# A hybrid attention and state-space block: a third result buffer, the state cast first, an opening by block, the last tile in halves, and the state operand by one VectorE product

**Profile.** How to read it: one execution, slowest core, us unless ns; L and a number is a source line. 1 busy time by engine, 2 the same in 40 slices (tenths; PEclk the granted TensorE clock), 3 DMA queues, 4 the chain that set the end, 5 groups by cost and what they waited for, 6 DMA issues and landing times.

```text
span 2670.8 us, 43641 instructions; the slowest of 8 cores (2646.3 to 2670.8 us)
## 1 busy us (share of the span) xinstructions
PE 2447.1 (92%) x14447; PEld 1328.4 (50%) x14668; DVE 1484.7 (56%) x1729; ACT 1229.0 (46%) x2682; POOL 846.2 (32%) x767
## 2 busy tenths in 40 slices
PE   4999999899899999999999988988989877999998
PEld 3765676566566544444444444433444433444443
DVE  3365465665675645866658577675866843111123
ACT  5422333333333364743357677776777766000001
POOL 1100000000000000100017777787767777233310
PEclk7999999999999999999999999999999989999999
DMA  9833434444434565444445747557565677765564
GB/s 218 203 57 67 79 63 94 98 80 94 98 80 90 102 119 102 97 96 79 83 84 118 151 94 148 131 135 134 116 149 119 139 135 169 193 143 113 110 171 136
DMA packets 141690, 312.76 MB, mean 117 GB/s; under 512 B 24352, under 2 KB 83744, under 8 KB 121376
## 3 DMA queue, kind: packets, MB, share of 16 engines
q0 software_dynamic: 25744, 155.46, 34.2%
q1 hardware_dynamic: 115728, 154.50, 20.6%
HBM read 420.27 MB, written 40.57 MB: 173 GB/s over the span
## 4 chain that ended last, share of the span: by engine, by line
PE 59%; DVE 10%; DMA 9%; ACT 9%; issue 8%; POOL 4%; SPq 1%; DVEq 0%; ACTq 0%; POOLq 0%; another core or an unknown queue 0%
PE ps L834 37%; PE ps L865 8%; PE ps L1142 4%; PE ps L1088 4%; DMA arena<-csd 3%; DVE arena L1629 2%; ACT arena L1384 2%; DMA Gd<-arena 2%; DMA arena<-x 2%; PE ps L985 1%; ACT arena L1215 1%; DMA arena<-Og 1%; DVE arena L1584 1%; POOL arena L1839 1%; ACT arena L1205 1%
## 5 line engine op out<-in xcount | busy, mean ns | idle before, releaser
L834 PE MATMUL ps<-xnT,wbf 128*128 128x512 bf16 x6980 | 1598.9, 385 | 18.5 <-issue 5.9
L834 PEld LDWEIGHTS ps<-xnT,wbf 128*128 128x128 bf16 x7168 | 701.0, 99 | 849.9 <-issue 62.3
L865 PE MATMUL ps<-wbf,xnT 128*128 128x256 bf16 x2880 | 326.0, 275 | 10.1 <-DVE xnT L1426 5.3
L1761 POOL DMA_DIRECT2D wbf<-wt x145 | 82.5, 569 | 743.0 <-PE ps L834 456.4
L865 PEld LDWEIGHTS ps<-wbf,xnT 128*128 128x128 bf16 x2880 | 302.9, 119 | 27.7 <-issue 12.1
L1629 DVE SCALAR_TENSOR_TENSOR arena<-arena,half 128x1024 f32<-128x1024 f32 x144 | 244.1, 1695 | 77.1 <-ACT arena L1333 66.1
L1172 ACT ACTIVATE arena<-arena 128x256 bf16<-128x256 f32 (+1 forms) x192 | 89.2, 465 | 277.6 <-DVE arena L1543 270.9
L1827 POOL TENSOR_TENSOR arena<-arena,cst_s 128x1024 f32<-128x1024 f32 x64 | 168.1, 2628 | 52.4 <-DMA arena<-csd 52.3
L1690 DVE TENSOR_TENSOR arena<-arena 128x1024 bf16<-128x1024 f32 x64 | 111.6, 1744 | 98.7 <-ACT arena L1384 98.7
L1629 DVE SCALAR_TENSOR_TENSOR arena<-arena,cst_s 128x1024 f32<-128x1024 f32 x120 | 154.2, 1285 | 19.3 <-ACT arena L1333 10.4
L1384 ACT ACTIVATE arena<-arena 128x128 f32<-128x128 f32 x512 | 155.9, 390 | 17.1 <-POOL arena L1827 17.1
(11 more groups left out here) (172 smaller groups left out, 2809.0 us busy)
## 6 DMA issues: line engine op xcount, KB each, us to landing
wbf<-wt POOLq DMA_DIRECT2D x136, 1024.0 KB, 10.0
arena<-csd SPq DMA_DIRECT2D x64, 512.0 KB, 6.3
arena<-x SPq DMA_DIRECT2D x16, 1024.0 KB, 13.6
arena<-ecd SPq DMA_DIRECT2D x128, 128.0 KB, 5.2
arena<-Og SPq DMA_DIRECT2D x32, 390.0 KB, 4.9
Og<-arena SPq DMA_DIRECT2D x64, 130.0 KB, 3.6
Gd<-arena SPq DMA_DIRECT2D x32, 256.0 KB, 6.4
arena<-Gd SPq DMA_DIRECT2D x32, 256.0 KB, 4.3
```

Of the source, the lines that this page charges most:

```text
L834: ins = PE.matmul(out=bank(b0 + tt), lhsT=wb[:, kc, ct * 128:(ct + 1) * 128], rhs=rhs(koff + kc, tt), start=(first and kc == 0), stop=(las ...
L865: ins = PE.matmul(out=oap, lhsT=m.xnT[:, kc, t0:t0 + d * 127 + 1:d], rhs=wb[:, kc, 0:256], start=(kc == 0), stop=(kc == KC - 1))
```

**Old kernel.**

| | us |
|---|---|
| median of three runs | 2677.52 (2675.63 to 2973.31) |
| the profiled execution | 2671.83, its slowest core's span 2670.8 |
| TensorE busy in the span | 2447.1 (92%), granted clock 0.967 |
| VectorE, ScalarE, GpSimd busy | 1484.7, 1229.0, 846.2 |
| TensorE busy, 0 to 60 us (clock 0.80, transfers 220 GB/s) | 22.75 |
| TensorE busy, 60 to 120 us (clock 0.97, 220 GB/s) | 55.34 |
| TensorE busy, 120 to 180 us (clock 1.00, 70 GB/s) | 56.45 |
| TensorE busy, 180 to 1400 us (clock 0.98) | 1164.61 |
| TensorE busy, 1400 to 2260 us (clock 0.95) | 759.16 |
| VectorE, ScalarE, GpSimd busy, 1400 to 2260 us | 576.93, 639.43, 641.54 |
| TensorE busy, 2260 to 2671 us (clock 0.98) | 388.83 |
| last matmul's end to the last store's issue | 2658.1 to 2666.3 |

**Task.**

```python
xn = rms_norm(h, norm_w); proj = xn @ w_in
q, k, v, z_attn, z_ssd, xbc, dt_raw, gate_logits = jnp.split(proj, split_idx, axis=-1)
attn = dilated_mixture_attention(rope(q), rope(k), v)          # 3 groups, (window, dilation) (128,1) (512,4) (2048,16)
y_attn = (attn * silu(z_attn)) @ w_attn_br
xs, B, C = split(silu(causal_depthwise_conv(xbc)))             # 64 heads of 64, 8 groups of 8 heads, state 128
for each chunk of 128 tokens:                                  # cs = cumulative sum of dt * a in the chunk
    y_diag = (C B^T * exp(cs_l - cs_s), causal) @ (xs * dt)
    y_off  = C @ state * exp(cs)
    state  = state * exp(cs_end) + B^T @ (xs * dt * exp(cs_end - cs))
y_ssd = rms_norm((y_diag + y_off + xs * d_skip) * silu(z_ssd)) @ w_ssd_br
h = h + (gate0 * y_attn + gate1 * y_ssd) @ w_out
out = rms_norm(h, final_norm_w)
```

**Modification.** It has five parts. The buffer t2, which holds an item's result from the skip product to the square, has three copies in place of two (the third lies where the half of wendT that the history needed has been). In an item, ScalarE casts the state before the next item's exponentials, not after them, and TensorE does the matmuls of y_diag before those of y_state. The state operand xdtd of an item is made by one VectorE product at the end of the item before, in place of eight ScalarE copies in that item's turn. In the opening, weight tile 0 is requested at once, and the first two slots are done one block of 128 tokens at a time ("zb"), each behind its x tile's transposes. At the end, the last output tile goes through in two halves of 1024 columns; the attention result is loaded in one go at item 58, and some weight buffers of the output projection lie elsewhere.

```diff
         self.S = carve(43040, [128, 8, 512], F32)
-        self.wendT = carve(59424, [128, 8, 128], F32)
+        self.wendT = [carve(59424 + i * 2048, [128, 8, 64], F32) for i in range(2)]
         self.q1T = carve(63520, [128, 8, 64], F32)
...
         self.t1 = carve(97056, [128, 4, 128], F32)
-        self.t2 = [carve(99104 + i * 2048, [128, 4, 128], F32) for i in range(2)]
+        self.t2 = [carve(o, [128, 4, 128], F32) for o in (99104, 101152, 59424)]
         self.gst = carve(103200, [128, NO], BF16)
...
...
         self.Wo_a = carve(32768, [128, 2, D], BF16)
-        self.Wo_b = carve(59424, [128, 5, D], BF16)
+        self.Wo_b = [carve(o, [128, D], BF16) for o in (57376, 61472, 65568, 71712, 75808)]
         self.g0s = [self.mT[:, 14 + i, :] for i in range(2)]
-        self.AT = carve(43040, [128, 8, NO], BF16)
-        self.Wo_m = carve(43040, [128, 4, D], BF16)
+        self.AT = carve(43040, [128, 7, NO], BF16)
+        self.AT7 = carve(69664, [128, NO], BF16)
+        self.Wo_m = carve(40960, [128, 4, D], BF16)
         self.rs_bc = carve(81920, [128, NO], F32)
...
...
     for i in range(1, 4):
-        seq += [("xs", i), ("xq", i + 1), ("xt", i)]
-    seq += [("slot", ("za", 0, 0)), ("xs", 4), ("xq", 5), ("xt", 4), ("xs", 5), ("xq", 6), ("xt", 5), ("ze", ("za", 0, 0)),
-            ("xs", 6), ("xq", 7), ("xt", 6), ("xs", 7), ("xt", 7), ("tables",)]
+        seq += [("xs", i), ("xq", i + 1), ("xt", i), ("zb", i - 1)]
+    seq += [("xs", 4), ("xq", 5), ("xt", 4), ("zb", 3), ("xs", 5), ("xq", 6), ("xt", 5), ("zb", 4), ("ze", ("za", 0, 0)),
+            ("xs", 6), ("xq", 7), ("xt", 6), ("zb", 5), ("xs", 7), ("xt", 7), ("zb", 6), ("zb", 7), ("tables",)]
     za = [("za", n, h) for n in range(4) for h in range(2)]
...
     for n in range(1, 8):
-        seq += [("slot", za[n])] + work[n] + [("ze", za[n])]
+        seq += ([("slot", za[n])] if n > 1 else []) + work[n] + [("ze", za[n])]
     k = step_slots(0)
...
...
                 SP.wait_ge(*ev.at("ATd", 3))
-                SP.dma_start(out=m.AT[:, 0:6, :], in_=m.ATd[0:768, :].rearrange("(k p) t -> p k t", p=128)).then_inc(*ev.sig("at_front_landed", "AT", 0, by=16))
-            if q == 63:
-                SP.wait_ge(*ev.at("S_bf", 63))
-                SP.dma_start(out=m.AT[:, 6:8, :], in_=m.ATd[768:1024, :].rearrange("(k p) t -> p k t", p=128)).then_inc(*ev.sig("at_back_landed", "AT", 1, by=16))
+                SP.dma_start(out=m.AT, in_=m.ATd[0:896, :].rearrange("(k p) t -> p k t", p=128)).then_inc(*ev.sig("at_front_landed", "AT", 0, by=16))
+                SP.dma_start(out=m.AT7, in_=m.ATd[896:1024, :]).then_inc(*ev.sig("at_back_landed", "AT", 1, by=16))
         elif e[0] == "slot" and e[1][0] == "gate":
...
...
     SP.dma_start(out=m.fnw_b, in_=m.fnw_d[:, :].rearrange("p (a b) -> p a b", a=4)).then_inc(*ev.sig("fnw_landed", "fnw", by=16))
-    for tb in range(8):
+    for tb in range(7):
         SP.wait_ge(*ev.at("o scaled", tb))
...
             xres_load(tb + 2)
+    for hf in range(2):
+        SP.wait_ge(*ev.at("o scaled last", hf))
+        SP.dma_start(out=m.out[896:1024, hf * 1024:(hf + 1) * 1024].rearrange("t (a b) -> t a b", a=2), in_=m.obuf[1][:, 2 * hf:2 * hf + 2, :],
+                     ).then_inc(*ev.sig("out_stored1", "out", 7 + hf, by=16))
     SP.wait_ge(*ev.at("out", 6))
-    SP.wait_ge(*ev.at("out", 7))
+    SP.wait_ge(*ev.at("out", 8))
 
...
...
     def attn(kc, tt):
-        return m.AT[:, kc, tt * 512:(tt + 1) * 512]
+        return (m.AT[:, kc, :] if kc < 7 else m.AT7)[:, tt * 512:(tt + 1) * 512]
 
...
             x_transpose(e[1])
+        elif e[0] == "zb":
+            i = e[1]
+            wb = tile(("za", 0))
+            PE.wait_ge(*ev.at("xnT", i))
+            oap = bank(2 * (i // 4) + (i % 4) // 2)[:, (i % 2) * 256:(i % 2) * 256 + 256]
+            for kc in range(KC):
+                ins = PE.matmul(out=oap, lhsT=m.xnT[:, kc, NO + i * 128:NO + (i + 1) * 128], rhs=wb[:, kc, 0:256], start=(kc == 0), stop=(kc == KC - 1))
+            if i % 4 == 3:
+                ins.then_inc(*ev.sig("projected", "proj", ("za", 0, i // 4)))
+                free[2 * (i // 4)] = free[2 * (i // 4) + 1] = ("za", 0, i // 4)
         elif e[0] == "dt":
...
...
                 free[7] = ("S", q)
-            PE.wait_ge(*ev.at("S_bf", q))
-            wait_bank(6)
-            for pr in range(4):
-                ins = PE.matmul(out=bank(6)[:, pr * 128:(pr + 1) * 128], lhsT=m.S_bf[q % 2][:, pr * 128:(pr + 1) * 128], rhs=m.CT[b][:, cs],
-                                start=True, stop=True)
-            ins.then_inc(*ev.sig("y_state", "O", q))
-            free[6] = ("t1", q)
             PE.wait_ge(*ev.at("MT", q))
...
...
             free[5] = ("t2", q)
+            PE.wait_ge(*ev.at("S_bf", q))
+            wait_bank(6)
+            for pr in range(4):
+                ins = PE.matmul(out=bank(6)[:, pr * 128:(pr + 1) * 128], lhsT=m.S_bf[q % 2][:, pr * 128:(pr + 1) * 128], rhs=m.CT[b][:, cs],
+                                start=True, stop=True)
+            ins.then_inc(*ev.sig("y_state", "O", q))
+            free[6] = ("t1", q)
 
...
...
         wait_bank(*range(b0, b0 + 4))
+        if tb == 7:
+            for hf in range(2):
+                for kc in range(KC):
+                    for n in (2 * hf, 2 * hf + 1):
+                        ins = PE.matmul(out=bank(b0 + n), lhsT=m.mT[:, kc, tb * 128:(tb + 1) * 128], rhs=m.wo(kc, n), start=(kc == 0), stop=(kc == KC - 1))
+                ins.then_inc(*ev.sig("projected", "proj", "o last", hf))
+            continue
         for kc in range(KC):
...
...
         A.wait_ge(*ev.at("act", ("x", g, 3)))
-        if q >= 2:
-            A.wait_ge(*ev.at("ysq", q - 2))
+        if q == 2:
+            A.wait_ge(*ev.at("tm", HS[-1]))
+        if q >= 3:
+            A.wait_ge(*ev.at("ysq", q - 3))
         for pr in range(4):
-            ins = A.activation(out=m.t2[q % 2][:, pr, :], in_=m.xact[g % 2][:, pr, cs], func=AF.Copy, scale=cst[:, C_DSK + 4 * g + pr:C_DSK + 4 * g + pr + 1])
+            ins = A.activation(out=m.t2[q % 3][:, pr, :], in_=m.xact[g % 2][:, pr, cs], func=AF.Copy, scale=cst[:, C_DSK + 4 * g + pr:C_DSK + 4 * g + pr + 1])
         ins.then_inc(*ev.sig("x_skip", "skip", q))
-
-    def x_dt_end(q):
-        g, c = q // 8, q % 8
-        A.wait_ge(*ev.at("tm", ("x", g, 3)))
-        A.wait_ge(*ev.at("wendT"))
-        if q >= 2:
-            A.wait_ge(*ev.at(*(("ST", q - 2) if (q - 2) % 8 < 7 else ("ST", q - 3))))
-        for j in range(8):
-            ins = A.activation(out=m.xdtd[q % 2][:, j * 64:(j + 1) * 64], in_=m.xs_tm[g % 2][:, c, j * 64:(j + 1) * 64], func=AF.Copy,
-                               scale=m.wendT[:, c, 64 + g * 8 + j:65 + g * 8 + j])
-        ins.then_inc(*ev.sig("x_dt_end", "xdtd", q))
 
...
...
         elif e[0] == "pre" and e[1] >= -1:
+            if e[1] >= 0:
+                state_cast(e[1])
             q = e[1] + 1
...
...
                 ins.then_inc(*ev.sig("decay_exp", "E", q))
-            if e[1] >= 0:
-                state_cast(e[1])
         elif e[0] == "item":
...
                 x_skip(e[1])
-            q = e[1] + 1
-            if 0 <= q < 64:
-                g, c = q // 8, q % 8
-                if c < 7:
-                    x_dt_end(q)
             if e[1] >= 1:
...
...
     A.activation(out=m.rs_bc, in_=m.rs_bc, func=AF.Exp, scale=-0.5).then_inc(*ev.sig("y_rs", "rs_bc"))
-    for tb in range(8):
+    for tb in range(7):
         ss2 = m.stat[:, 80 + tb:81 + tb]
...
         A.activation(out=m.obuf[tb % 2], in_=m.xres[tb % 2], func=AF.Square, accum_out=ss2).then_inc(*ev.sig("o_squared", "o squared", tb))
+    A.wait_ge(*ev.at("out", 5))
+    for hf in range(2):
+        A.wait_ge(*ev.at("res last", hf))
+        A.activation(out=m.obuf[1][:, 2 * hf:2 * hf + 2, :], in_=m.xres[1][:, 2 * hf:2 * hf + 2, :], func=AF.Square, accum_out=m.stat[:, 87 + hf:88 + hf]).then_inc(*ev.sig("o_squared", "o squared last", hf))
 
...
...
                         in1=nwT.unsqueeze(2).to_broadcast([128, KC, 128]), op=ALU.mult).then_inc(*ev.sig("x_normed", "xnT", i))
+
+    def x_dt_end(q):
+        g, c = q // 8, q % 8
+        V.wait_ge(*ev.at("tm", ("x", g, 3)))
+        V.wait_ge(*ev.at("wendT"))
+        if q >= 2:
+            V.wait_ge(*ev.at(*(("ST", q - 2) if (q - 2) % 8 < 7 else ("ST", q - 3))))
+        V.tensor_tensor(out=m.xdtd[q % 2].rearrange("p (j f) -> p j f", j=8), in0=m.xs_tm[g % 2][:, c, :].rearrange("p (j f) -> p j f", j=8),
+                        in1=m.wendT[1][:, c, g * 8:g * 8 + 8].unsqueeze(2).to_broadcast([128, 8, 64]), op=ALU.mult).then_inc(*ev.sig("x_dt_end", "xdtd", q))
 
...
...
                 V.tensor_tensor(out=m.MT[q % 2], in0=m.csrow[q % 2], in1=m.CBs[c // 4][:, c % 4, :].unsqueeze(1).to_broadcast([128, 8, 128]), op=ALU.mult).then_inc(*ev.sig("m_done", "MT", q))
+        elif e[0] == "item" and e[1] == -1:
+            x_dt_end(0)
         elif e[0] == "item" and e[1] >= 0:
...
...
```

(47 more changed lines are left out.)

**Predicted.** TensorE sets the pace, busy 2447 of 2671 us, so its idle time and slow clock could be won. The terms summed to minus 83, so 2594 us, taken as 2598 for what the estimates leave out; range 2566 to 2640.

**Outcome.** Run time went up by 0.64%.

The changed kernel takes 2692.49 us (median of 5 runs, 2687.48 to 2892.82), the kernel before 2677.52. The ratio of after to before is 1.0064, 95% interval 1.004 to 1.0088: slower by 0.6%. The prediction had 2598 us.

The account below looks back on a forecast made before the run.

Parts of the forecast that it names:

- VectorE pays about 0.7 us for each product, and is then about 70% busy: Chunk stretch: 56 products of 2.00 us leave ScalarE; VectorE pays about 0.7 us for each, at about 70% busy.
- The third buffer takes the ring through GpSimd out of ScalarE's path: Chunk items: ScalarE no longer waits for GpSimd's addition of the squares two items back; no separate size given.
- The cast goes ahead of 2.43 us of exponentials: Chunk items: ScalarE's state cast, for which TensorE waits 89.0 us in 34 waits, comes before eight exponentials of 2.43 us.
- Some 25 us of waiting remain, minus 62: Chunk stretch: of TensorE's 89.0 us wait for the state cast some 25 us should remain, so minus 62.
- Fewer dips of the granted clock, minus 9: TensorE's clock, 0.83 in a stretch with waits against 1.00 right behind one, dips less often: minus 9 us.
- The attention result loaded earlier, minus 7: TensorE's wait for the attention result: loading it earlier wins 7 of the 7.6 us.
- Opening by block, with the first weights requested at once, minus 4: Opening: early blocks fill TensorE's holes, 22.8 busy of 60 us, with transfers at 220 GB/s anyway: minus 4 us.
- Last tile in halves, minus 1.5: End: residual sum and square half as long behind the last matmul, less one GpSimd addition of 0.55: minus 1.5 us.
- the other side: Chunk items: exponentials, MT and y_diag wait for VectorE's state chain, projection banks come free later: 2700 us; slower 0.02.

**Why the prediction was wrong.**

The prediction was 2598 us, faster by 3%; the kernel took 2692.49, slower by 0.6%. The main cause is the load that the change put on VectorE in the chunk stretch (the 64 items among the projections, 1400 to 2260 us), where it shares its SBUF access with a GpSimd that is busy 631 of 865 us. With the state operand made on ScalarE again the kernel took 2662.01 us and the chunk stretch 831.9 us instead of 865.2; with an unread copy of the same product added on VectorE, for which nothing waits, it took 2695.68 us and the stretch 868.7. The 33 us follow the load and not the user of the result.

That load is not all of the miss. The stretch was to fall by 71 us and grew by 5.5, so 76.5 us are missing there. The load accounts for 33.3 of them. The other 43 are missing with the operand on ScalarE too, where TensorE still waits 70 us in the stretch. Outside it the opening came out 12 us worse than forecast, and it is the largest part of what the kernel lost against the one before (8.0 of the 11.8 us by which the five stretches grew in all).

- **VectorE pays about 0.7 us for each product, and is then about 70% busy.** This step failed, and it decides the outcome. The 0.68 us was read from additions that read PSUM. The product reads two SBUF operands and took 1.2 us on average: 0.68 when it started with GpSimd idle, 1.81 (median) when a GpSimd operation was under way. This is the lock on the shared port pair that the Trainium skill (SBUF — State Buffer, section "SBUF: two separate sides") describes, and the trace agrees with it. It could be read from the kernel before: there VectorE's decay of the state, as wide as the product and with both inputs in SBUF, took 0.68 us with GpSimd idle and 0.96 on average, and its taps 1.28 and 1.72. VectorE was busy 583 us of the stretch before and 681 after (68 and 79%). In sums of instruction durations it is 601 and 708 us, 66 of the rise the product and 38 the taps, which went to 2.03 us. Most of the taps' growth is not the product's doing: with the product on ScalarE they still take 1.98. VectorE works in program order, so it is late with all that it releases. TensorE waits for the state operand 39.2 us (mean of eight cores). ScalarE is busy 100 us less, but its tanh waits 116 us for the taps, where it waited 36 us before and waits 84 with the product on ScalarE, so a third of that relief was spent in waiting for VectorE.
- **The third buffer takes the ring through GpSimd out of ScalarE's path.** Right, but overvalued. The waits of the skip copies for GpSimd's sum of squares (75.7 us, mean of eight cores) are gone. With the product on ScalarE, three buffers against two are worth 14.7 us of the stretch. VectorE's instructions, the same ones, last 630 us in sum with three and 602 with two.
- **The cast goes ahead of 2.43 us of exponentials.** It does shorten the wait that I looked at: with the product on ScalarE the wait for the cast is 23.2 us, and 50.7 with the cast behind the exponentials. But the stretch is 831.9 us with it and 828.7 without: the wait only changed its name.
- **Some 25 us of waiting remain, minus 62.** This term failed by its size. I had reckoned the residual of one wait (25 us; the one for the cast measured 25.8 over the eight cores after the change) and took it for the residual of all. TensorE's waits in the stretch sum to 91.6 us, 81.5 before, and to 70.2 with the product on ScalarE.
- **Fewer dips of the granted clock, minus 9.** There were none fewer, as there was no less waiting: 77 us at the lower level (1.2 GHz) in the stretch, 75 before. Where the waits did shrink, with the product on ScalarE, it was 43 us. Half of the 32 us less is 16 us of work won, an estimate for a TensorE that is at work all through it; its busy time in the stretch fell by 12 us, from 775 to 763.
- **The attention result loaded earlier, minus 7.** That wait of 7.6 us is gone, but TensorE now stands 5.3 us for the gated state-space output a few microseconds later. The stretch from item 63 to the last matmul fell by 1.6 us.
- **Opening by block, with the first weights requested at once, minus 4.** Wrong in sign: plus 8.0 us. I had seen that transfers run at 220 GB/s through the opening, and did not draw the conclusion: a weight tile requested at once takes its time from the x tiles. ScalarE began on the second x tile at 21.0 us instead of 14.0 (medians of the eight cores), and all of the opening hangs on that chain. With the old opening put back, the first query projection began at 118.6 us again, and the kernel took 2681.83 us.
- **Last tile in halves, minus 1.5.** Right in direction; 3.1 us measured (13.1 to 10.0). The one GpSimd addition more, counted at 0.55 us, took 0.19.

The prediction had also said what would speak for the other side, at 2700 us: a VectorE that carries the products too, exponentials that wait for the state chain behind it, and projection banks given back late. In time this is close to what happened, and the late VectorE is its cause too. But the largest new wait of TensorE, the 39.2 us at the state matmul for the product itself, is not in it.

Open: of the 78 us by which the product raises VectorE's instruction time (630 to 708), 55 times 0.68 is 37 us, 29 more are the product standing beside GpSimd, and 12 lie in VectorE's other instructions; what each costs in kernel time was not separated by a run. The matmuls of y_diag ahead of those of y_state were not put back in any run, so it is not shown what they are worth: the kernel with the product on ScalarE is 27.8 us shorter in the stretch than the one before, and the third buffer's 14.7 and the cast's place do not add up to that. The kernel with the product on ScalarE took 2646.64 us with the cast behind the exponentials and 2662.01 with it ahead, while their chunk stretches differ by 3.2 us only. Part of the rest lies before the stretch (1269.2 against 1274.0 us in the attention part), where the two have the same instructions, and the runs show no cause for it. Kernels with the same instructions there range from 1268.3 to 1275.9 us, so the 3.0 us that the changed kernel lost in that part are not shown to be an effect of the change.

**What to carry to other kernels.**

Price work that moves to another engine at the duration that it has there beside its neighbours, not at the shortest row of that shape: if both operands lie in SBUF and GpSimd is busy, take the mean of such rows, and count what it does to that engine's other instructions. When one wait makes up nearly all of the idle time, work out how soon the next producer is ready before counting it as won: here two thirds of the wait for the cast went (73.9 to 25.8 us, mean of eight cores) and the sum of the waits rose (81.5 to 91.6). When the transfer engines are nearly always busy, as here in the opening (89% of the first 60 us, 220 GB/s), an earlier request delays somebody else's, so ask first whose chain is the longer.

**What the runs showed that I had not expected.**

A product with no reader, 55 of them in the stretch and 67 us of VectorE's time, took the kernel from 0.9953 to 1.0073 of the time before, 1.2% (medians 2662.01 and 2695.68 us). All 209 VectorE products with two SBUF inputs that started inside a GpSimd operation ended 0.55 to 0.59 us after it, so that 0.68 us became up to 2.73, while operations with a PSUM input took 0.68 us whatever GpSimd did. A third buffer by itself made the same VectorE instructions 28 us longer (602 to 630 us); more of them started while GpSimd was at work (888 of 985 taps against 824), which is the likely cause. And to free ScalarE of 100 us of work made it wait 32 us more for VectorE's taps (84 to 116).
